# First rows loaded alone, weight blocks stored at first use, results stored by GpSimd

**Trace summary.** One profiled execution on the slowest core, in us unless ns is written; L12 is line 12 of the kernel. 1 busy time (PEld: TensorE's weight loads), 2 busy tenths in 40 slices (PEclk: granted clock), 3 DMA queues, 4 the chain that ended last, 5 costly groups with the idle time before them and its releaser, 6 DMA issues.

```text
span 2860.2 us, 46271 instructions; the slowest of 8 cores (2836.2 to 2860.2 us)
## 1 busy us (share of the span) xinstructions
PE 2738.6 (96%) x15104; PEld 1274.1 (45%) x15388; DVE 1655.7 (58%) x2261; ACT 1013.4 (35%) x2273; POOL 456.3 (16%) x795
## 2 busy tenths in 40 slices
PE   5888997999999999999999999999999999999998
PEld 2444443444444444444444444444444444444443
DVE  4665554565565656556565656656655665765522
ACT  4734332333333334323333333333333333433311
POOL 2521101111011111102111111211102111120100
PEclk9999998999999999999999999999999999999999
DMA  9485799686666657665665656566565656755453
GB/s 187 148 179 129 170 218 188 183 249 170 209 171 201 197 154 231 167 228 165 194 193 167 222 166 217 161 186 217 155 223 163 223 166 182 222 169 192 149 194 123
DMA packets 255716, 531.20 MB, mean 186 GB/s; under 512 B 183919, under 2 KB 186829, under 8 KB 208250
## 3 DMA queue, kind: packets, MB, share of 16 engines
q1 hardware_dynamic: 250586, 495.98, 56.9%
q0 software_dynamic: 4896, 32.24, 7.0%
HBM read 458.07 MB, written 59.34 MB: 181 GB/s over the span
## 4 chain that ended last, share of the span: by engine, by line
PE 87%; DMA 6%; DVE 3%; issue 2%; ACT 1%; POOL 0%; SPq 0%; DVEq 0%; ACTq 0%; POOLq 0%
PE psum L1014 40%; PE psum L1028 19%; PE psum L882 11%; PE psum L999 8%; PE psum L888 7%; DMA actT<-xn 3%; DMA ring<-w_gu 1%; DMA wgu_s<-ring 1%; DVE fb L1291 1%; PE psum L945 1%; PE psum L970 1%; DMA ring<-wgu_s 1%; DMA xb<-x 1%; DMA ring<-w_down 1%; PE psum L928 0%
## 5 line engine op out<-in xcount | busy, mean ns | idle before, releaser
L1014 PE MATMUL psum<-actF,ring 128*128 128x512 bf16 x5420 | 1226.2, 381 | 40.0 <-DMA ring<-w_gu 17.0
L1014 PEld LDWEIGHTS psum<-actF,ring 128*128 128x128 bf16 x5568 | 535.5, 98 | 658.6 <-issue 42.0
L1028 PE MATMUL psum<-ring,hT 128*128 128x512 bf16 x2742 | 632.5, 379 | 4.9 <-DVE fb L1388 1.0
L1372 DVE TENSOR_TENSOR hT<-sgate,psum 128x512 bf16<-128x512 bf16 x352 | 241.0, 685 | 426.5 <-PE psum L1014 418.7
L1028 PEld LDWEIGHTS psum<-ring,hT 128*128 128x128 bf16 x2816 | 275.1, 98 | 334.9 <-issue 6.4
L1179 ACT ACTIVATE sgate<-psum 128x512 bf16<-128x512 f32 (+1 forms) x374 | 213.0, 570 | 509.0 <-PE psum L1014 501.6
L882 PE MATMUL psum<-actT,ring 128*128 128x512 bf16 x1440 | 339.8, 382 | 14.0 <-DMA actT<-xn 10.7
L1130 ACT ACTIVATE Sbf<-S 128x512 bf16<-128x512 f32 x256 | 160.8, 629 | 414.1 <-DVE S L1318 287.8
L1421 POOL TENSOR_SCALAR stat<-stat 128x1 f32<-128x1 f32 (+1 forms) x260 | 65.2, 251 | 1240.2 <-ACT junk L1138 723.8
L888 PE MATMUL psum<-ring,actT 128*128 128x512 bf16 x1014 | 234.1, 379 | 0.6 <-issue 0.2
L882 PEld LDWEIGHTS psum<-actT,ring 128*128 128x128 bf16 x1472 | 143.5, 98 | 190.3 <-issue 22.7
(11 more groups left out here) (175 smaller groups left out, 1962.6 us busy)
## 6 DMA issues: line engine op xcount, KB each, us to landing
ring<-wgu_s SPq DMA_DIRECT2D x160, 1024.0 KB, 6.7
ring<-win_s SPq DMA_DIRECT2D x70, 1024.0 KB, 6.1
ring<-wdn_s SPq DMA_DIRECT2D x58, 1024.0 KB, 6.3
xb<-x SPq DMA_DIRECT2D x64, 512.0 KB, 11.3
y<-xb SPq DMA_DIRECT2D x64, 512.0 KB, 3.9
ring<-wout_s SPq DMA_DIRECT2D x30, 1024.0 KB, 5.3
ring<-wdn_s SPq DMA_DIRECT2D x30, 768.0 KB, 4.9
ring<-w_gu POOLq DMA_DIRECT2D x14, 1024.0 KB, 13.7
```

The source lines that it names most:

```text
L1014: ins = h.matmul(bank(it)[:, 0:T], sv[:, 0 if k == "G" else 1, kc, lo:lo + 128], actF_of(t)[:, kc, 0:T], start=(kc == 0), stop=(kc == 7))
L1028: ins = h.matmul(bank(key)[0:P, :], hT_of(t)[:, fc, j * 128:j * 128 + P], sv[:, f, :], start=(fc == 0), stop=(fc == NFC - 1))
L1372: h.tensor_tensor(hT_of(t)[:, fc, 0:T], sgate[g % 2][:, 0:T], bank(it)[:, 0:T], ALU.mult).then_inc(S["u_hm"], 1)
```

**Timings so far.**

| | before |
|---|---|
| time, median of 3 runs | 2852.32 us |
| the profiled execution: time, and its span on the slowest core | 2862.04 us, 2860.2 us |
| spans of the 8 cores | 2836.2 to 2860.2 us |
| TensorE matmul busy | 2738.6 us (96%) |
| VectorE busy | 1655.7 us (58%) |
| ScalarE busy | 1013.4 us (35%) |
| GpSimd busy | 456.3 us (16%) |
| DMA, queue of GpSimd (software) | 32.24 MB, 7.0% of 16 engines |
| DMA, hardware queues | 495.98 MB, 56.9% |

**Task.**

```python
def layer(x, pool_hist, n_valid, S0, g_pre_mix, w_in, w_pool, pool_scale, lb, g_hg_norm,
          w_out, g_post_mix, g_pre_ffn, w_gate, w_up, w_down, g_post_ffn):
    h = rmsnorm(x, g_pre_mix)
    z = h @ w_in
    u, zq, zf, zi, zg = jnp.split(z, [D_POOL, D_POOL + D_HG, D_POOL + 2 * D_HG, D_POOL + 3 * D_HG], axis=-1)
    u_ext = jnp.concatenate([pool_hist.astype(u.dtype), u], axis=1)
    y_pool = pool_mix(u_ext, n_valid, w_pool, pool_scale)   # trailing means over 2/4/8/16 frames, map per group
    new_pool = u_ext[:, -POOL_HIST:]
    lbf = lb.astype(jnp.float32)
    q = jax.nn.silu(zq.astype(jnp.float32))
    fgate = lbf + (1.0 - lbf) * jax.nn.sigmoid(zf.astype(jnp.float32))
    kin = (1.0 - lbf) * jax.nn.sigmoid(-zf.astype(jnp.float32))
    S1, o = hgrn_run(S0.astype(jnp.float32), to_heads(q), to_heads(kin),
                     to_heads(zi.astype(jnp.float32)), to_heads(jnp.log(fgate)))  # gated recurrence, 4 heads x 128
    o = rmsnorm(o.transpose(0, 2, 1, 3), g_hg_norm).reshape(B, L, D_HG)
    y_hg = (o * jax.nn.silu(zg.astype(jnp.float32))).astype(x.dtype)
    y_mix = jnp.concatenate([y_pool.astype(x.dtype), y_hg], axis=-1) @ w_out
    x = x + rmsnorm(y_mix, g_post_mix)
    h2 = rmsnorm(x, g_pre_ffn)
    f = (jax.nn.silu(h2 @ w_gate) * (h2 @ w_up)) @ w_down
    x = x + rmsnorm(f, g_post_ffn)
    return x, new_pool, S1
```

**Change tried.**

`plan_start` is another order of the same items (the first five lines of either are shown). `stored_at` now gives 2 only for the gate/up blocks 1 and 3 and 1 for all others; before it gave 2 for the gate/up blocks 1, 3, 5, 7 and 9 and for the middle w_down block of either half. In `TILE` the transpose ("N1T", 2, 3) stands 33 items earlier. GpSimd issues its first two converting loads once the second row tile of x has landed, the third after the second rstd of tile 1 and the others after the fourth, where before the first went out at once and the others after the third row tile. The stores of y and ys are issued by GpSimd, in its own order of work, right after the rstd of the same DX item.

```diff
--- before.py
+++ after.py
@@ -158,38 +158,38 @@
 
 def plan_start():
     return [
-        ("N1S", 1, 0), ("N1T", 1, 0), ("N1S", 1, 1), ("N1T", 1, 1), ("N1S", 1, 2), ("N1S", 1, 3), ("N1C", 1, 0),
-        ("N1C", 1, 1), ("N1C", 1, 2), ("N1T", 1, 2), ("N1R", 1, 0), ("N1T", 1, 3), ("N1C", 1, 3), ("W", 1, "f", 0),
-        ("N1S", 0, 0), ("N1R", 1, 1), ("W", 1, "q", 0), ("W", 1, "f", 1), ("N1R", 1, 2), ("N1R", 1, 3),
-        ("W", 1, "q", 1), ("W", 1, "q", 2), ("N1C", 0, 0), ("XL", 2), ("N1R", 0, 0), ("W", 1, "v", 0), ("GA", 1, 0),
-        ("W", 1, "f", 2), ("GB", 1, 0), ("GA", 1, 1), ("GB", 1, 1), ("GA", 1, 2), ("W", 1, "f", 3), ("W", 1, "v", 1),
...
+        ("N1S", 1, 0), ("N1R", 1, 0), ("N1T", 1, 0), ("N1S", 1, 1), ("N1S", 1, 2), ("N1T", 1, 1), ("N1T", 1, 2),
+        ("N1C", 1, 0), ("N1T", 1, 3), ("N1C", 1, 1), ("N1S", 1, 3), ("N1C", 1, 2), ("N1C", 1, 3), ("W", 1, "f", 0),
+        ("W", 1, "f", 1), ("N1R", 1, 1), ("W", 1, "q", 0), ("W", 1, "f", 2), ("W", 1, "q", 1), ("N1S", 0, 0),
+        ("N1C", 0, 0), ("N1R", 1, 2), ("W", 1, "v", 0), ("N1R", 1, 3), ("GA", 1, 0), ("W", 1, "q", 2), ("N1R", 0, 0),
+        ("W", 1, "f", 3), ("XL", 2), ("GB", 1, 0), ("GA", 1, 1), ("GB", 1, 1), ("GA", 1, 2), ("N1T", 0, 0),
...
@@ -287,11 +287,7 @@
 
 
 def stored_at(key):
-    if key[0] == "wgu":
-        return 1 + key[1] % 2
-    if key[0] == "wdn":
-        return 1 + (key[1][1] == 1)
-    return 1
+    return 2 if key in (("wgu", 1), ("wgu", 3)) else 1
 
 
 TILE = [
@@ -307,12 +303,12 @@
     ("N1C", 2, 1), ("Q", 1, 2), ("N1S", 2, 3), ("OS", 1, 2), ("U", 0, 13), ("S", 1, 3, 0), ("N1C", 2, 2),
     ("N1T", 2, 1), ("G", 0, 14), ("N1T", 2, 2), ("OY", 1, 2), ("U", 0, 14), ("G", 0, 15), ("S", 1, 3, 1),
     ("U", 0, 15), ("A", 1, 3), ("G", 0, 16), ("U", 0, 16), ("S", 1, 3, 2), ("G", 0, 17), ("N1R", 2, 3), ("OS", 1, 3),
-    ("E", 1, 2), ("O", 1, 3), ("U", 0, 17), ("Q", 1, 3), ("G", 0, 18), ("TL", 1, 2), ("N1C", 2, 3), ("TL", 1, 3),
+    ("E", 1, 2), ("O", 1, 3), ("U", 0, 17), ("Q", 1, 3), ("G", 0, 18), ("TL", 1, 2), ("N1C", 2, 3), ("N1T", 2, 3), ("TL", 1, 3),
     ("E", 1, 3), ("U", 0, 18), ("G", 0, 19), ("U", 0, 19), ("OY", 1, 3), ("G", 0, 20), ("U", 0, 20), ("G", 0, 21),
     ("U", 0, 21), ("FQ", 1, 0), ("F", 1, 0, 0), ("F", 1, 0, 1), ("FR", 1, 0), ("F", 1, 1, 0), ("FQ", 1, 1),
     ("N2S", 1, 0), ("F", 1, 1, 1), ("F", 1, 2, 0), ("FR", 1, 1), ("FQ", 1, 2), ("N2S", 1, 1), ("F", 1, 2, 1),
     ("FQ", 1, 3), ("N2C", 1, 0), ("F", 1, 3, 0), ("FR", 1, 2), ("N2C", 1, 1), ("F", 1, 3, 1), ("N2S", 1, 2),
-    ("S", 1, 3, 3), ("D", 0, 0, 0, 0), ("D", 0, 0, 0, 1), ("N1T", 2, 3), ("D", 0, 0, 0, 2), ("D", 0, 0, 0, 3),
+    ("S", 1, 3, 3), ("D", 0, 0, 0, 0), ("D", 0, 0, 0, 1), ("D", 0, 0, 0, 2), ("D", 0, 0, 0, 3),
     ("D", 0, 0, 1, 0), ("FR", 1, 3), ("GA", 2, 0), ("N2T", 1, 0), ("W", 2, "f", 0), ("D", 0, 0, 1, 1), ("N2T", 1, 1),
     ("W", 2, "q", 0), ("N2T", 1, 2), ("N2C", 1, 2), ("W", 2, "q", 1), ("N2C", 1, 3), ("D", 0, 0, 1, 2), ("N2S", 1, 3),
     ("N2T", 1, 3), ("W", 2, "q", 2), ("GB", 2, 0), ("DQ", 0, 0, 0), ("D", 0, 0, 1, 3), ("W", 2, "q", 3),
@@ -1422,7 +1418,6 @@
             q.wait_ge(esem, eno)
             h.tensor_tensor(stat_of(t)[0:P, out:out + n], stat_of(t)[0:P, e:e + n], mhalf[0:P, 0:n], ALU.pow).then_inc(osem, 1)
 
-        load_cast(0)
         h.dma_start(out=ident[:, :], in_=cid_d).then_inc(S["ld_id"], 16)
         h.memset(hist, 0.0).then_inc(S["hist_zero"], 1)
         h.memset(mhalf, -0.5)
@@ -1431,16 +1426,9 @@
         h.memset(cy[:, :], 0.0)
         h.memset(S32[0][:, :, :], 0.0).then_inc(S["const_pool"], 1)
         q.wait_ge(S["const_pool"], 1)
-        q.wait_ge(ld_x[1][2], 16)
-        for n in range(len(blocks)):
-            if n > 0 and ("LD", n) in first_loads:
-                load_cast(n)
-            if n == 2:
-                h.dma_start(out=late(1, 1), in_=cwp_d).then_inc(S["ld_wp"], 16)
-        q.wait_ge(S["hist_zero"], 1)
-        for c in range(2):
-            h.dma_start(out=hist[32 * c + 17:32 * c + 32, :], in_=cpool_d[c]).then_inc(S["ld_cpool"], 16)
-        h.dma_start(out=late(8, 1)[0:64, :], in_=cbs_d).then_inc(S["ld_bs"], 16)
+        q.wait_ge(ld_x[1][1], 16)
+        load_cast(0)
+        load_cast(1)
         for it in items:
             k = it[0]
             if k == "LD" and it not in first_loads:
@@ -1475,6 +1463,17 @@
                 t, j = it[1], it[2]
                 q.wait_ge(S["n1_sq"], no("N1S", t, j))
                 rstd(t, j, 4 + j, 8 + j, 1, DEPS, S["n1_e"], no(*it), S["n1_rstd"])
+                if it == ("N1R", 1, 1):
+                    load_cast(2)
+                if it == ("N1R", 1, 3):
+                    load_cast(3)
+                    h.dma_start(out=late(1, 1), in_=cwp_d).then_inc(S["ld_wp"], 16)
+                    for n in range(4, len(first_loads)):
+                        load_cast(n)
+                    q.wait_ge(S["hist_zero"], 1)
+                    for c in range(2):
+                        h.dma_start(out=hist[32 * c + 17:32 * c + 32, :], in_=cpool_d[c]).then_inc(S["ld_cpool"], 16)
+                    h.dma_start(out=late(8, 1)[0:64, :], in_=cbs_d).then_inc(S["ld_bs"], 16)
             elif k == "N2S":
                 t, j = it[1], it[2]
                 q.wait_ge(S["n2_sq"], no(*it))
@@ -1501,6 +1500,12 @@
                 q.wait_ge(S["d_ss"], no(*it))
                 h.tensor_tensor(stat_of(t)[0:P, 60 + j:61 + j], stat_of(t)[0:P, 56 + j:57 + j], mhalf[0:P, 0:1], ALU.pow).then_inc(
                     S["d_rstd"], 1)
+                q.wait_ge(S["d_x"], no(*it))
+                if t == 0:
+                    h.dma_start(out=ys_d, in_=xs_sb[:, :]).then_inc(S["st_ys"], 16)
+                else:
+                    r0 = (t - 1) * TT + j * 128
+                    h.dma_start(out=y_d[r0:r0 + 128, :], in_=x_of(t, j)).then_inc(st_y[t % 3][j], 16)
 
     def sync_program(h):
         q = Mono(h)
@@ -1576,14 +1581,6 @@
                 if t == 2:
                     h.dma_start(out=gpm_bc[:, :], in_=gpm_d.partition_broadcast(128)).then_inc(S["ld_gain"], 16)
                     h.dma_start(out=gpf_bc[:, :], in_=gpf_d.partition_broadcast(128)).then_inc(S["ld_gain"], 16)
-            elif k == "DX":
-                t, j = it[1], it[2]
-                q.wait_ge(S["d_x"], no(*it))
-                if t == 0:
-                    h.dma_start(out=ys_d, in_=xs_sb[:, :]).then_inc(S["st_ys"], 16)
-                else:
-                    r0 = (t - 1) * TT + j * 128
-                    h.dma_start(out=y_d[r0:r0 + 128, :], in_=x_of(t, j)).then_inc(st_y[t % 3][j], 16)
             elif k == "SO":
                 c = it[2]
                 q.wait_ge(S["s_mul"], no("S", 0, 0, c))
```

**Outcome.** New time over old: 0.9916, so faster.

| | before | after |
|---|---|---|
| time, median of 5 runs each | 2857.22 us | 2831.59 us |
| profiled execution: span of the slowest core | 2860.2 us | 2828.7 us |
| spans of the 8 cores | 2836.2 to 2860.2 us | 2823.9 to 2828.7 us |
| granted clock in 400 to 500 us, slowest core | 0.89 | 0.98 |

The ratio is 0.9916, with a 95% interval of 0.9904 to 0.9929: the kernel is 24 us faster (20 to 27 by the interval).

The account below looks back on a forecast made before the run. TensorE was taken as the bound, busy 2738.6 of 2860.2 us. From 2852 us: -15 for weight storing, -4 at the start, -8 in the cycles, +1 for GpSimd's stores, giving 2826 us, range 2804 to 2848.

Parts of the forecast that it names:

- the main terms: 400 to 500 us: second casts of weights removed, -15 us; cycles: transposes into actT issued earlier, SyncE freed, -8 us.
- its term: 400 to 500 us: five casts become plain reloads, 18 of 25 us won, less 3 for stores: -15 us.
- the deduction: Stores moved to 200 to 400 us hold ring buffers earlier: 3 us taken off the 18 won.
- 32 us of DMA work: 400 to 500 us: five casts at about 6.5 us of all queues each leave the full stretch.
- -4: Start: first normalised row's load lands some 8 us sooner, but the first projection's cast is issued later: -4 us.
- the part of the step that named it: Cycles: SyncE no longer waits 145 us for line 1408 ahead of stores; shares -8 us with the earlier transpose.
- the +1: Stores issued by GpSimd delay its small rstd steps and the last landing: +1 us.
- The reason given for the range: Range 2804 to 2848 us: idle time caps the gain and nothing moved is on the path in the cycles.
- -8 for the transpose: Cycles: last row tile's transpose precedes the output projection, against 10.1 us of waits; with SyncE freed, -8 us.
- strongest way to the slower side: GpSimd's 65 stores hold back rstd and x reloads: 1.5 us each, +96 us, 2921 us; slower by over 2%: 0.03.
- 28 us of idle time: Cycles, 600 to 2800 us: TensorE was said to idle 28 us.
- cap of 120 us: Whole kernel: only TensorE's idle time, some 120 us, and slow clock can be won.

**Why the prediction was right, and where its steps were not.**

The forecast was 2826 us, 26 us under before, in a range of 2804 to 2848. The measured time is 2831.59 us, 24 us under before by the ratio. The waits that the main terms name were there and went away. That the sum came so close is luck: the storing of weights won about 5 us more than its term, the stores by GpSimd cost 7 us more than theirs, and the two errors cancelled. Stages below are cut at the gate and up projections: a tile runs from its first gate/up weight load to that of the next tile of 512 rows, the tail from the last such load to the end; the median core is the median of the eight.

**The main cause: weight blocks stored at first use.** Before, five gate/up blocks and two w_down blocks were converted from float32 a second time, in tile 2, with the DMA engines full (share 1.01 from 400 to 500 us). TensorE waited 17.0 us for two of them on the slowest core, and its clock fell to the lower level for short stretches (granted 0.89 from 400 to 500 us). With the new rule of storing alone, in a kernel otherwise as before, the time was 2840.29 and 2843.24 us where before gave a median of 2861.61 beside it, about 20 us. That is most of the 24 us, but not an exact part of them, as the kernel before was itself 9 us slower in that round than beside the kernel after; in the same round a kernel that differs from the one after only in the moment of its stores took 0.9893 of the time before, 31 us less. The storing rule is thus some two thirds to five sixths of the gain. Tile 2 fell by 9.9 us on the median core and from 197.8 to 176.8 us on the worst. The opposite cut, the old rule in the kernel after, gave 2844.73 and 2855.31 us and brought the waits for the conversions back (11.6 us). The prediction took 18 us for this and deducted 3 for stores that hold ring buffers in tile 1, 15 us net. On the median core the deduction was not needed: tile 1 took 222.6 us with the stores in it and 223.2 without. On single cores it was: with the new rule the longest tile 1 was 228.2 us (230.0 in the kernel whose stores by GpSimd come one step later), with the old one 224.7. Its working has a gap as well: it took 32 us of DMA work out of the full stretch for five conversions, though five plain reloads come in their place. By the page before, 495.98 MB in 56.9% of the span, a block of 1.05 MB costs some 3.4 us there (an estimate), so the exchange saves about 15 us, and the five stores moved to tile 1 about 17 more, which happens to give the same 32. The DMA share from 400 to 500 us fell from 1.01 to 0.78.

**What the metric added.** The term is larger in the metric than on a typical core. Waits for converted loads in tile 2 were 4.4 to 7.0 us on six cores and 16.3 and 17.0 us on the other two, and the time is that of the slowest. In the profiled executions, the eight cores of the kernel after end within 4.8 us of each other where they ended within 24.0; in its other four timed runs the spread was 5.5 to 14.1 us. The prediction had costed the profiled core, which is the slowest, so its size suited the metric.

**The transpose issued earlier.** It was given 8 us together with SyncE's freedom from the stores. The prediction named 10.1 us of waits for it. The transpose alone earned it: tiles 3 to 15 took 6.9 us less after, and with only the transpose put back late they took 7.7 us more and the waits for it 8.2 us again. With the stores back on SyncE they kept 2144.6 us. The 145 us that SyncE waited ahead of stores cost TensorE nothing, so the part of the step that named it falls.

**The start.** The size was right (-4, measured -4.5), the reading was not. The prediction said that the first row tile landed at 17.3 us because conversions shared the queues. That landing is the third row tile's. ScalarE squared the first row tile at 7.80 us already, and it then waited: GpSimd held its queue for the third row tile, then issued ten loads, and computed the first rstd (the normalising factor of a row tile) at 23.07 us. After, that rstd runs at 11.03 us and the first transpose at 13.6 instead of 25.5. Of these 12 us only 4.5 reach the first gate projection, and the runs show part of the reason: TensorE now waits for w_in (2.0 and 1.8 us) with the DMA engines as full as before (share 1.01 from 30 to 60 us in both), and from 60 to 90 us its granted clock is 0.80 on the slowest core, where it was 1.00. How much each of the two takes was not tried. With the loads issued as before but the new order kept, the first gate projection came 9.2 us later. So the early rows are on the path, but the prediction's size agreed with the net result without its cause.

**The stores by GpSimd.** The prediction gave +1 us for them; they cost 8. With the stores alone put back on SyncE the kernel took 2822.11 to 2824.28 us, against 2831.59 (8.4 us by the stages of the profiles). The loss has two parts. In front of the last tile, GpSimd and VectorE took turns, 3.3 us a row tile instead of 2.4, and the gate/up stage of tile 16 went from 76.5 to 80.1 us (79.3 us on the four cores that only waited, 80.9 on those whose clock was also at the lower level for 3.4 us behind the wait); with the store moved behind the next rstd, still on GpSimd, it was 76.5 again. The other 4.8 us are at the very end. The last packet landed at 2822.64 us and the span ends at 2828.7, and SyncE had seen the last landing and finished by 2823.05. What runs on from there is GpSimd's closing drain (start, us, engine, instruction):

```
before            2853.48 3.59 GpSimd DRAIN      last packet 2858.93, end 2860.2
stores by SyncE   2815.44 3.19 GpSimd DRAIN      last packet 2820.93, end 2822.2
after             2820.00 8.50 GpSimd DRAIN      last packet 2822.64, end 2828.7
```

The step that failed here is the +1: late rstd steps and the last landing were named, but the turns in front of the last tile and the closing drain were priced at almost nothing. The reason given for the range, that nothing moved is on the path in the cycles, does not fit its own -8 for the transpose. The prediction sought a cost of the stores in the cycles (its strongest way to the slower side had 1.5 us a store, 96 us for 64 of the 65 stores). There the stores were hidden: they landed in 8.9 us instead of 3.9, and SyncE waited 39.4 us for them ahead of loads of x, but tiles 3 to 15 were not slower. The Trainium skill, page DMA: Bandwidth & Descriptors, section Issuing engines are not separate DMA queues, says that DMAs run on the same 16 DMA engines whichever engine starts them, and that issuing from several at once saves only the sequencer's time for the issue. The runs agree: 52 waits and 145.4 us of SyncE went away, and tiles 3 to 15 took 2144.7 us with the stores on GpSimd and 2144.6 with them on SyncE.

**The bound on the gain.** The prediction read 28 us of idle time in 600 to 2800 us from the busy time of one core. Most of it was not idle. That core's page lists 15104 matmuls for 15388 weight loads, and the waits of this stretch add up to 17.4 us, of which the transposes are 10.1. In 600 to 2780 us that core shows 2152.5 us of busy TensorE, and the six cores with all records 2170.9 to 2174.7. So the cap of 120 us was set too high; the terms had been taken from the waits, which is why the sum did not suffer. The Trainium skill, page Trainium Kernel Development and Optimization, section Best Practices, asks to judge the distance to the roofline by MFU (the share of the peak arithmetic that is used) and by the busy share of the weight loads, not by matmul busy time. The trace agrees on the second: in 600 to 2780 us the weight loads were busy 994.8 us on the core with missing records and 996.2 to 998.5 on the six with all, and their count was complete on every core (15388).

The time lies in the range, and within 2% of before, to which the prediction gave 0.91. What remains open: what the new order of the start is worth by itself, and where the 2 us of tile 2 beyond the storing rule come from (171.0 us after, 173.2 with the storing rule alone; with only the transpose put back late it is 171.8, so at most about 1 us is the transpose). The closing drain was seen in the traces, but no run changed the last stores alone.

**What to carry to other kernels.**

Where a stretch has full DMA engines, look for work in it that could have been done once, earlier, in a stretch with room: here five second conversions, removed by a rule of one line, gave about 20 us where the whole change gave 24, and the longest tile 2 of a core fell twice as far as the median one (21 and 10 us). A store put on an engine that also feeds another engine's chain belongs behind the next step of that chain, not behind its own: here this was 3.6 us. Look also at what ends the program: here a last store issued by GpSimd came with a tail 4.8 us longer. Before idle time is taken from busy time, compare the counts of matmuls and weight loads, and take the sum from the waits.

**What the runs showed of the hardware.**

GpSimd's closing drain took 8.50 us when it had issued its last store just before (8.47 us in the run with the store behind the next rstd), and 3.59 and 3.19 us when it had issued none lately, on every one of the eight cores. In the kernel after, the drain outlasted the last packet by 5.9 us and set the end of the program. Why it takes that long was not tried; issuing only the last tile's stores from SyncE would show what is won.

Moving the stores off SyncE changed their landing from 3.9 to 8.9 us in the median, although at the end of the kernel, with little other traffic, the last four landed in 3.0 us where SyncE's took 2.6 us.

The eight cores ran the same program and waited 4.4 to 17.0 us for the conversions of tile 2 in the kernel before: with the DMA engines full (share 0.95 to 1.01 from 400 to 500 us), they drew very unequal shares of the delay. The clock followed: in that stretch it was granted at 0.89 and 0.88 on the two cores that waited longest, and at 0.95 to 0.98 on the other six. With the five second conversions alone taken out, the spans lay within 11.2 us instead of 24.0.

A short time at the lower clock level could be priced: in the gate/up stage of the last tile, four cores of the kernel after had the lower level for 3.4 us and took 80.9 us, and the four without it took 79.3. So 3.4 us at the lower level cost 1.6 us.
